# Two chains of blocks regrouped from {0} and {1, 2, 3, sample} to {0, 1} and {2, 3, sample}, with the expert passes between them reordered

## The chip, the cores and the metric

The kernel runs on one core of a Trainium2 chip. The metric is device time in microseconds (us), the median of several runs. TensorE does the matmuls (PE in the profile), VectorE the elementwise work, reductions and top-16 searches (DVE), ScalarE the activations and copies (ACT), GpSimd issues the gathers (POOL), SyncE issues the plain loads (SP).

## The reference

One decoder layer over 512 prompt tokens and 8 sample tokens, model width 1024, all in float32. What matters here is its order and its last part:

```python
h = x + W_out [retention heads | differential attention heads](norm(x) @ W_in)
h = h + CrossAttn(norm(h), memory K/V)              # 4 heads, 256 memory tokens
h = h + PEER(norm(h))                               # below
y = norm(h)

def peer_rows(xb, w_pq, sub_keys, peer_u, peer_v):  # 8 heads, top 16 of 128 x 128 experts
    q = (xb @ w_pq).reshape(n, 8, 2, 128)
    s = einsum('nhcd,hckd->nhck', q, sub_keys)      # 16 score rows of 128 for each token
    top_s, top_i = top_k(s, 16)
    best, pos = top_k(all 256 sums of the two halves, 16); g = softmax(best)
    a = gelu(einsum('nd,nhkd->nhk', xb, peer_u[idx]))   # U: 128 rows for each token
    return einsum('nhk,nhkd->nd', g * a, peer_v[idx])   # V: 128 rows for each token
```

Each token picks 128 of 16384 experts; each expert has a row of 1024 floats in `peer_u` and one in `peer_v`.

## The kernel before, in words

The prompt is four blocks (0 to 3) of 128 tokens; the 8 sample tokens are a fifth, small block (`SMP`). Up to the mixing heads all blocks are worked on together. From W_out on the work goes in two chains, `GROUPS`: a dense chain for group 0, then one for group 1. Each chain has the same stages, named by their weights: `mix` (W_out), `mq`, cross attention over the memory (`cross`), `mo`, and the router (`pq`, 16 score rows called x, with `top16` on DVE after each). A "job" is one block times 512 columns of a weight, 8 matmul steps. Chain 1 also holds the sample's cross attention over its own cache: eight key tiles (`mk`) on DVE and eight value tiles (`mv`) on PE.

The experts of one block are two passes. The U pass: 128 gathers (L594, each fetches one row of 4 KB for each of 128 tokens, 0.5 MB), and for each gather one dot product on DVE (`dot_products`, L1238), which frees its slot. The V pass: 128 gathers again, and for each of them four matmul instructions on PE (`expert_rows`, L1787), which free the slot and add up in two PSUM banks. Between them lie a gelu (ACT) and `row_weights` (DVE). Before the U pass `select_head` (DVE, eight for each block) finds the experts of a block; after each of its eight calls POOL may issue 16 more gathers of the U pass.

The order of gathers is written out in `ORDER` and POOL issues them in that order alone. Nine slots are free throughout; eight more lie in the weight buffers and can be used from the end of chain 1's router on. `plan_gathers` gives each gather its slot and the gather before it there, for whose use POOL waits.

Before the change the U pass and the V pass of block 0 lie inside chain 1: the stages call `expert_step(g, place)` at named places, and DVE's list `U_PLACES` and PE's list `V_PLACES` say where a step of 8 rows stands (16 steps each). Every engine is in order, so a step that waits for a row holds all that stands behind it. After chain 1 follows the tail: U1 V1 U2 V2, sample, U3 V3. In chain 1 the experts of block 1 are selected inside the router loop (`select_head(g, x // 2)`), those of 2, sample and 3 in the tail on DVE while PE does V passes.

Of the kernel before, what the change touches and what calls it, by code (L numbers as in the profile page):

```python
# [43 lines left out]
PH = 8  # L44
# [123 lines left out]
def used_through(kind, b):  # L168
# [4 lines left out]
          ("r3", 2560), ("ring", 3 * 2048), ("s", 1104), ("toe", 2048), ("g", 1024), ("t", 4096)]  # L173
# [12 lines left out]
GROUPS = ([0], list(range(1, NB)))  # L186
# [84 lines left out]
def build(nc, x_prompt, x_sample, mem_prompt, cache_diff_k, cache_diff_v, page_table, state_ret, cache_mem_k,  # L271
# [4 lines left out]
    with ExitStack() as ctx:  # L276
# [96 lines left out]
        N_MIX = TURN  # L373
        N_EV = {}
        n = TURN + 1
# [54 lines left out]
        TVF = [at("r2", 5120, NSUB * TOPK)] + [at("xtm", NSUB * TOPK * i, NSUB * TOPK) for i in range(NB - 1)]  # L430
        TIFB = [at("r2", 5376, NSUB * TOPK)] + [at("xtm", 1024 + NSUB * TOPK * i, NSUB * TOPK) for i in range(NB - 1)]
# [23 lines left out]
        IDXF = at("const", CO["decayT"][0] + NSEL, NSEL)  # L455
# [19 lines left out]
        def mtile_arrived(eng, n):  # L475
# [10 lines left out]
        assert len(U_PLACES) == len(V_PLACES) == NSEL // CHUNK  # L486
# [4 lines left out]
        def _(sp):  # L491
# [6 lines left out]
            for t, (name, c0, kind) in enumerate(WTILES):  # L498
# [22 lines left out]
                if kind == "mq1" and c0 == 0:  # L521
                    sp.wait_ge(s["xn_ready"], TURN + 2)
                    sp.dma_start(G, g_cross[0].partition_broadcast(P)).then_inc(s["gains_loaded"], 16)
                if kind in ("mo0", "mo1") and c0 == 0:
                    sp.wait_ge(s["xn_ready"], TURN + (1 if kind == "mo0" else 2 + len(GROUPS[1])))
# [11 lines left out]
                if kind == "pq0" and c0 == 0:  # L537
                    sp.wait_ge(s["co_taken"], 1)
# [21 lines left out]
        def _(pool):  # L560
# [36 lines left out]
            pool.wait_ge(s["mixed_turned"], NB - 1)  # L597
# [23 lines left out]
        def _(act):  # L621
# [144 lines left out]
            def mixed_copy(b):  # L766
                act.wait_ge(s["mixed_turned"], b)
# [3 lines left out]
            head_sqrt(0, 0, 1)  # L771
            xt_block(N_MIX, 0)
            head_sqrt(1, 1, NBLK)
# [9 lines left out]
            def keep_weights(b):  # L783
                act.wait_ge(s["w_turned"], b + 1)
                link(act.copy(WTS, PS[:, 7 if b == 0 else 4, P:2 * P]))
# [9 lines left out]
            def expert_step(g, place):  # L795

                if g and place == GELU_PLACE:
                    weight_gelu(0)
                if g and place == TURN_PLACE:
                    keep_weights(0)  # L800
                    spread(0, 0)
                if g and place in V_PLACES and place != V_PLACES[-1]:
                    spread(0, V_PLACES.index(place) + 1)
# [10 lines left out]
            for g, blocks in enumerate(GROUPS):  # L814
# [5 lines left out]
                if g == 0:  # L820
                    mixed_copy(1)
# [3 lines left out]
                if g == 0:  # L825
                    head_sqrt(2, SMP, NB)
# [67 lines left out]
            def rows_wanted(b):  # L894
                weight_gelu(b)
# [4 lines left out]
            gate_exp(1)  # L900
            rows_wanted(1)
# [13 lines left out]
        def _(dve):  # L915
# [304 lines left out]
            head_norm(0, 0, 1, SQ)  # L1220
# [25 lines left out]
            def expert_step(g, place):  # L1246

                for n in range(NSEL // CHUNK):
                    if g and place == U_PLACES[n]:
                        dot_products(0, CHUNK * n, CHUNK * n + CHUNK)  # L1250
                if g and place == GELU_PLACE:
                    row_weights(0)
# [26 lines left out]
            def select_head(b, h):  # L1279
# [36 lines left out]
                number = (sidx_row if b == SMP else IDXF)[0:r, h * TOPK:h * TOPK + TOPK]  # L1316
# [694 lines left out]
```

## Time and profile before

| what | value |
|---|---|
| median of 3 runs | 2325.94 us (2323.11 to 2328.35) |
| the profiled execution, its own time | 2343.9 us |
| its span in the trace | 2341.9 us, 17442 instructions |
| PE, DVE, POOL busy | 1517.6, 1393.7, 1213.6 us |
| chain 0 (group 0), first job of `mix` to the last selection | 502 to 671 us |
| chain 1 (group 1), first job to the last selection | 671 to 1258 us |
| tail | 1258 to 2342 us |
| gathers | 1040, 616.9 MB of the 726.2 MB moved |

Times in the rows are microseconds from the start of the span, "mean ns" excepted. A row of a timeline gives start, duration, engine, line, operation, what is written and read, how many instructions are merged in it, and in brackets how long the engine stood idle before it and what it waited for. Busy time of PE is modelled, so the starts say more than the sums.

### The profile page before, as it was taken

The page shows a single profiled execution, that of the slowest core. Times are in us where ns is not written, and L with a number is a line of the kernel's source. Part 1 is how long each engine was busy: PE and PEld are TensorE (multiplying, and loading weights), DVE is VectorE, ACT ScalarE, POOL GpSimd, SP SyncE. Part 2 cuts the span into 40 slices and gives each one's busy share as a digit, 9 for nine tenths or more (in the row PEclk, how much of TensorE's full clock was granted, in tenths as well). Part 3 has the DMA queues.
Part 4 walks back from the last instruction along what each step waited for, and adds up shares of the span by engine and source line. Part 5 has one row for each costly group of instructions (what it writes and reads, how often), then busy time and mean ns, then how long its engine had stood idle before and what let it go on. Part 6 is the DMA issues. An engine that isn't in the chain of part 4 may idle for free.

```text
span 2341.9 us, 17442 instructions
## 1 busy us (share of the span) xinstructions
PE 1517.6 (65%) x6048; PEld 667.2 (28%) x6048; DVE 1393.7 (60%) x3124; ACT 199.0 (8%) x440; POOL 1213.6 (52%) x1126
## 2 busy tenths in 40 slices
PE   6999498987664925888991003994005999000998
PEld 3444243554632512233551001221001222000222
DVE  2878942361877776411589889965988304788000
ACT  3124200012001101001100000000000000100000
POOL 0311202100126866333344777777777776877774
PEclk9999698969876956799996556997557997555999
DMA  7786538564548988977774999999999999899998
GB/s 265 278 303 217 186 139 329 188 230 162 189 143 339 335 329 310 393 274 278 273 296 130 337 364 385 409 409 393 398 360 382 409 409 358 313 371 378 400 409 334
DMA packets 208423, 726.18 MB, mean 310 GB/s; under 512 B 20192, under 2 KB 25056, under 8 KB 197968
## 3 DMA queue, kind: packets, MB, share of 16 engines
q0 software_dynamic: 160368, 616.91, 69.3%
q1 hardware_dynamic: 39776, 99.22, 11.4%
q10 hardware_dynamic: 8192, 8.95, 1.1%
q8 instruction: 48, 0.79, 0.1%
q14 instruction: 39, 0.32, 0.0%
HBM read 714.96 MB, written 10.04 MB: 310 GB/s over the span
## 4 chain that ended last, share of the span: by engine, by line
PE 48%; POOL 25%; DVE 10%; issue 8%; DMA 6%; ACT 2%; SPq 0%; ACTq 0%; POOLq 0%; DVEq 0%
POOL arena L594 25%; PE ps L1787 20%; PE ps L1570 15%; PE ps L1947 3%; DVE arena L925 3%; DMA arena<-in_peer_v,arena 3%; DMA arena<-in_peer_u,arena 2%; DVE arena L1238 1%; DMA arena<-in_cache_diff_v,arena 1%; PE ps L1531 1%; PE ps L1965 1%; PE ps L1677 1%; PE ps L1853 1%; ACT ps L636 1%; PE ps L1743 1%
## 5 line engine op out<-in xcount | busy, mean ns | idle before, releaser
L594 POOL DMA_INDIRECT arena<-in_peer_u,arena x520 | 629.5, 1211 | 425.7 <-issue 153.3
L1238 DVE CUSTOM_DVE_ANT_0 arena<-arena 128x1024 f32<-128x1024 f32 x512 | 618.1, 1225 | 105.1 <-DMA arena<-in_peer_u,arena 95.5
L594 POOL DMA_INDIRECT arena<-in_peer_v,arena x520 | 495.2, 952 | 285.2 <-PE ps L1787 167.7
L1787 PE MATMUL ps<-arena 128*32 128x512 f32 x2048 | 589.0, 619 | 8.8 <-DMA arena<-in_peer_v,arena 7.0
L1570 PE MATMUL ps<-arena 128*128 128x512 f32 x960 | 434.3, 608 | 7.9 <-ACT arena L646 5.1
L1778 PE MATMUL ps<-arena 128*128 128x128 f32 x4 | 1.9, 474 | 541.6 <-DVE arena L925 541.6
L1787 PEld LDWEIGHTS ps<-arena 128*32 128x32 f32 x2048 | 166.3, 112 | 425.6 <-issue 307.7
L1570 PEld LDWEIGHTS ps<-arena 128*128 128x128 f32 x960 | 182.7, 194 | 238.1 <-issue 229.9
L925 DVE TENSOR_TENSOR arena<-arena,ps 128x512 f32<-128x512 f32 (+6 forms) x59 | 48.9, 830 | 291.6 <-PE ps L1787 165.8
L925 DVE TENSOR_TENSOR arena<-arena 128x256 f32<-128x256 f32 (+7 forms) x339 | 196.9, 608 | 21.1 <-DMA arena<-in_state_ret 6.7
L1778 PEld LDWEIGHTS ps<-arena 128*128 128x128 f32 x4 | 0.7, 182 | 544.6 <-DVE arena L925 544.6
L585 POOL DMA_INDIRECT arena<-in_cache_diff_k,arena x32 | 45.2, 1411 | 178.5 <-DVE arena L983 139.3
L1947 PE MATMUL ps<-arena 128*128 128x128 f32 (+1 forms) x512 | 128.7, 411 | 1.2 <-DVE arena L1436 0.8
L925 DVE TENSOR_TENSOR arena<-ps,arena 128x512 f32<-128x512 f32 (+2 forms) x56 | 32.9, 610 | 138.2 <-PE ps L1680 39.4
L1947 PEld LDWEIGHTS ps<-arena 128*128 128x128 f32 x512 | 86.0, 215 | 40.0 <-issue 7.0
L1326 DVE CAST arena<-ps 128x128 uint32<-128x128 f32 x4 | 1.1, 273 | 157.5 <-PE ps L1774 157.5
L585 POOL DMA_INDIRECT arena<-in_cache_diff_v,arena x32 | 31.8, 994 | 120.9 <-PE ps L1677 109.7
L1531 PE MATMUL ps<-arena 128*128 128x128 f32 (+1 forms) x224 | 35.9, 324 | 71.9 <-DVE arena L934 63.9
L983 DVE TENSOR_REDUCE arena<-arena 128x32 f32<-128x2048 f32 x32 | 73.2, 2287 | 1.1
L792 ACT COPY arena<-arena 128x8 f32<-128x8 f32 x64 | 12.7, 204 | 544.0 <-PE ps L1787 543.8
L1531 PEld LDWEIGHTS ps<-arena 128*128 128x128 f32 (+1 forms) x224 | 31.6, 176 | 76.8 <-DVE arena L934 47.9
L659 ACT ACTIVATE arena<-ps 128x512 f32<-128x512 f32 x36 | 21.5, 597 | 303.7 <-PE ps L1570 303.6
(228 smaller groups left out, 1281.7 us busy)
## 6 DMA issues: line engine op xcount, KB each, us to landing
arena<-in_w_pq SPq DMA_DIRECT2D x8, 2048.0 KB, 15.2
arena<-in_w_in SPq DMA_DIRECT2D x7, 2048.0 KB, 10.8
arena<-in_peer_u,arena POOLq DMA_INDIRECT x520, 6.3
arena<-in_peer_v,arena POOLq DMA_INDIRECT x520, 8.8
arena<-in_w_out SPq DMA_DIRECT2D x4, 2048.0 KB, 8.6
arena<-in_w_mq SPq DMA_DIRECT2D x4, 2048.0 KB, 13.4
arena<-in_w_mo SPq DMA_DIRECT2D x4, 2048.0 KB, 14.0
arena<-in_cache_mem_k SPq DMA_DIRECT2D x8, 1024.0 KB, 8.0
```

Source lines behind the costliest of these rows:

```text
L585: pool.indirect_dma_start(SLOT[TILE_SLOT[n][0]], None, k_rows if kind == "k" else v_rows, bass.IndirectOffsetOnAxis(kv_idx[:, b * GRP + g: ...
L594: return pool.indirect_dma_start(slot, None, table[0], bass.IndirectOffsetOnAxis(idx.bitcast(U32), 0))
L636: last = act.activation(junk[0:r, :], src, ACT.Square, accum_out=ss[stage][0:r, u:u + 1])
L925: return dve.tensor_tensor(out, a, b, op)
L983: dve.tensor_reduce(S[:, 128 * b + 32 * g:128 * b + 32 * g + 32], SLOT[TILE_SLOT[n][0]].rearrange("p (x d) -> p x d", d=DH), AX.X, ALU.add ...
L1238: dve.tensor_tensor_reduce(row, row, QR[:, b, :], 1.0, 0.0, ALU.mult, ALU.add, DOTS[:, k:k + 1]).then_inc(s["u_used"], 1)
L1531: last = pe.transpose(tb[:, P * k:P * k + r], c, ident[0:r, 0:r])
L1570: last = pe.matmul(PS[0:r, PSUM_JOB + j % 2, :], xt[:, k, P * u:P * u + r], W[t % 2][:, k, :], start=(k == 0), stop=(k == KD - 1))
L1677: last = pe.matmul(PS[32 * j:32 * j + 32, 6, :], S[:, c0:c0 + 32], SLOT[TILE_SLOT[n][0]][:, 512 * j:512 * j + 512], start=(g == 0), stop=( ...
L1743: last = pe.matmul(PS[0:DB, 6, P * h:P * h + P], RQM[:, h, b, :], SLOT[TILE_SLOT[n][0]][:, P * h:P * h + P], start=False, stop=(b == DB - ...
L1787: last = pe.matmul(PS[32 * j:32 * j + 32, 6 + half, :], window(n, i, j), row[:, 512 * half:512 * half + 512], start=(n == 0 and i == 0), s ...
L1947: last = pe.matmul(PS[:, 4 + x % 2, 0:tokens], W[t % 2][:, k, P * (x % 4):P * (x % 4) + P], XT[:, k, first:first + tokens], start=(k == 0) ...
```

## The change

The groups become blocks 0, 1 and blocks 2, 3, sample. In chain 0 everything is done for two blocks; the router of chain 0 selects the experts of block 0 as before, and those of block 1 are selected by DVE at places of chain 1 (`HEAD_PLACES`). In chain 1 DVE gets the U passes of block 0 and of block 1 (32 steps of 8 dots); PE gets no V steps there. After chain 1 come V0, V1, U2, V2, sample, U3, V3. Since there are now two blocks in flight, the second block gets its own places for top-16 results and numbers.

```diff
-ORDER = [("u", 0), ("v", 0), ("u", 1), ("v", 1), ("u", 2), ("v", 2), ("u", SMP), ("v", SMP), ("u", 3), ("v", 3)]
+ORDER = [("u", 0), ("u", 1), ("v", 0), ("v", 1), ("u", 2), ("v", 2), ("u", SMP), ("v", SMP), ("u", 3), ("v", 3)]
...
-        if (kind, b) == ("u", 1):
+        if (kind, b) == ("v", 0):
             i = 0
         for k in range(DB if b == SMP else P):
-            slot = i % (9 if b == 0 else 17)
+            slot = i % (9 if (kind, b) in (("u", 0), ("u", 1)) else 17)
...
-GROUPS = ([0], list(range(1, NB)))
+GROUPS = ([0, 1], [2, 3, SMP])
+FIRST = len(GROUPS[0])
...
-        U_PLACES = ([("mix", i) for i in (0, 2, 4, 5, 6)] + [("mq", i) for i in (0, 1, 2, 4, 5, 6)]
-                    + [("cross", b) for b in (1, 2, 2, 3, 4)])
-        V_PLACES = ([("mk", b) for b in (1, 3, 5, 7)] + [("mv", b) for b in (2, 5)] + [("mo", i) for i in (0, 2, 4, 6)]
-                    + [("router", x) for x in (0, 2, 4, 6, 8, 10)])
-        GELU_PLACE, TURN_PLACE = ("cross", 4), ("mk", 0)
+        U_PLACES = ([("mix", i) for i in (1, 2, 3, 4, 5)] + [("mq", i) for i in range(6)] + [("cross", b) for b in (2, 3, 4)]
+                    + [("mk", b) for b in (0, 2, 4, 6)] + [("mv", b) for b in (0, 1, 2, 4, 5, 6)]
+                    + [("mo", i) for i in (0, 1, 3, 4, 5)] + [("router", x) for x in (1, 3, 5)])
+        U_STEPS = NSEL // CHUNK
+        GELU_PLACES = [("mk", 3), ("router", 7)]
+        HEAD_PLACES = [("mix", i) for i in range(6)] + [("mq", i) for i in range(2)]
+        GATE_PLACES = [("mq", i) for i in (2, 3, 5)]
...
-            head_norm(0, 0, 1, SQ)
+            for b in GROUPS[0]:
+                head_norm(b, b, b + 1, SQ)
...
             def expert_step(g, place):                       # DVE
-                for n in range(NSEL // CHUNK):
-                    if g and place == U_PLACES[n]:
-                        dot_products(0, CHUNK * n, CHUNK * n + CHUNK)
-                if g and place == GELU_PLACE:
-                    row_weights(0)
+                if g and place in HEAD_PLACES:
+                    select_head(1, HEAD_PLACES.index(place))
+                if g and place == GATE_PLACES[0]:
+                    gate_args(1)
+                    for x in WX:
+                        dve.memset(x, 0.0)
+                if g and place == GATE_PLACES[2]:
+                    gates(1)
+                if g and place in GELU_PLACES:
+                    row_weights(GELU_PLACES.index(place))
+                if g and place in U_PLACES:
+                    b, n = divmod(U_PLACES.index(place), U_STEPS)
+                    dot_products(b, CHUNK * n, CHUNK * n + CHUNK)
...
-                    if x % 2:
-                        dve.wait_ge(s["rs_taken"], NSUB * g + x + 1)
-                        select_head(g, x // 2)
+                    if g == 0 and x % 2:
+                        dve.wait_ge(s["rs_taken"], x + 1)
+                        select_head(0, x // 2)
...
-            add_expert_rows(0)
-            gate_args(1)
             turned_numbers(1)
-            dot_products(1, 0, NSEL)
-            gates(1)
-            row_weights(1)
+            dve.wait_ge(s["rs_taken"], 2 * NSUB)
             for h in range(PH):
                 select_head(2, h)
...
             gate_args(SMP)
+            add_expert_rows(0)
             turned_numbers(2)
...
-            def expert_step(g, place):                       # PE
-                if g and place == TURN_PLACE:
-                    weights_turned(0)
-                if g and place in V_PLACES:
-                    expert_rows(0, V_PLACES.index(place))
...
-            for b in range(1, NBLK):
-                numbers_turned(b)
+            numbers_turned(1)
+            for b in range(NBLK):
+                if b == 1:
+                    numbers_turned(2)
                 if b == 3:
+                    numbers_turned(3)
...
-                pe.wait_ge(s["y_ready"], PICKS.index(b))
+                if b:
+                    pe.wait_ge(s["y_ready"], PICKS.index(b))
                 for n in range(NSEL // CHUNK):
                     expert_rows(b, n)
```

The parts left out move buffers and waits along: the second block's top-16 results lie beside the first's, its numbers in a region of 128 columns of their own, ScalarE and SyncE wait for the counts that two blocks give.

## Rows read from the trace of the kernel before

**Rows 1.** Busy time by stage in the tail: PE, PEld, DVE, ACT, POOL, clock, DMA share, GB/s.
```profile
1441.00:1607.00 166.00, 164.97 (x513) 46.25 (x513) 115.49 (x483) 6.34 (x21) 125.72 (x133) 0.99 1.03 409
1607.00:1783.00 176.00, 0.28 (x2) 0.14 (x1) 159.15 (x263) 0.31 (x1) 138.22 (x125) 0.51 0.99 378
```

**Rows 2.** Timeline of PE, the two V passes of blocks 1 (its first piece) and 2.
```profile
1441.42 83.06 PE L1787 MATMUL ps<-arena 128*32 128x512 f32 x260 [0.64 <-issue]
...
1783.97 164.70 PE L1787 MATMUL ps<-arena 128*32 128x512 f32 x512
```

**Rows 3.** Timeline of PE in chain 0 and at the start of chain 1.
```profile
499.24 1.97 PE L1531 MATMUL ps<-arena 128*128 128x128 f32 x8 [6.36 <-DVE arena L925]
...
545.43 3.73 PE L1835 MATMUL ps<-arena 128*128 128x256 f32 x16 [1.12 <-ACT arena L646]
...
563.79 14.03 PE L1570 MATMUL ps<-arena 128*128 128x512 f32 x32 [1.11 <-ACT arena L646]
...
671.00 22.28 PE L1570 MATMUL ps<-arena 128*128 128x512 f32 x48
```

**Rows 4.** Timeline of DVE in chain 0: head norm, then the router.
```profile
493.63 1.30 DVE L925 TENSOR_TENSOR arena<-arena 128x512 f32<-128x512 f32 x2
...
613.62 0.29 DVE L1257 MAX8 arena<-ps 128x8 f32<-128x128 f32 x1
...
616.92 0.43 DVE L925 TENSOR_TENSOR arena<-arena 128x256 f32<-128x256 f32 x1
...
623.12 0.29 DVE L1257 MAX8 arena<-ps 128x8 f32<-128x128 f32 x1
```

**Rows 5.** Timeline of DVE in chain 1's router: top 16 of three blocks.
```profile
1229.57 0.69 DVE L1257 MAX8 arena<-ps 128x8 f32<-128x128 f32 x3
...
1233.54 0.68 DVE L1257 MAX8 arena<-ps 128x8 f32<-128x128 f32 x3
```

**Rows 6.** Timeline of DVE in chain 1, from mq to the key tiles.
```profile
758.92 1.21 DVE L1238 CUSTOM_DVE_ANT_0 arena<-arena 128x1024 f32<-128x1024 f32 x1
...
773.25 1.23 DVE L1238 CUSTOM_DVE_ANT_0 arena<-arena 128x1024 f32<-128x1024 f32 x1 [0.50 <-DMA arena<-in_peer_u,arena]
...
837.06 1.23 DVE L1238 CUSTOM_DVE_ANT_0 arena<-arena 128x1024 f32<-128x1024 f32 x1
...
859.44 0.18 DVE L1381 RECIPROCAL arena<-arena 128x4 f32<-128x4 f32 x1 [9.18 <-PE ps L1853]
...
915.38 2.28 DVE L925 TENSOR_TENSOR arena<-arena,ps 128x2048 f32<-128x2048 f32 x1
...
919.90 2.28 DVE L925 TENSOR_TENSOR arena<-arena,ps 128x2048 f32<-128x2048 f32 x1
```

**Rows 7.** Timeline of POOL: one gather each in chain 1 (U), chain 1 (V), tail (U).
```profile
697.40 1.99 POOL L594 DMA_INDIRECT arena<-in_peer_u,arena  x1 [0.30 <-issue]
...
1172.98 0.93 POOL L594 DMA_INDIRECT arena<-in_peer_v,arena  x1 [0.31 <-issue]
...
1643.15 0.97 POOL L594 DMA_INDIRECT arena<-in_peer_u,arena  x1 [0.30 <-issue]
```

**Rows 8.** Timeline of DVE in chain 1, from the sample's softmax to the router.
```profile
974.28 0.22 DVE L1399 TENSOR_REDUCE arena<-arena 128x32 f32<-128x64 f32 x1
...
984.23 0.69 DVE L925 TENSOR_TENSOR arena<-ps,arena 128x512 f32<-128x512 f32 x1 [2.06 <-PE ps L1894]
...
1024.33 0.69 DVE L925 TENSOR_TENSOR arena<-ps,arena 128x512 f32<-128x512 f32 x1 [0.29 <-PE ps L1894]
...
1039.39 0.69 DVE L925 TENSOR_TENSOR arena<-arena,ps 128x512 f32<-128x512 f32 x1 [10.45 <-PE ps L1570]
...
1106.89 4.86 DVE L934 SCALAR_TENSOR_TENSOR arena<-arena 128x1024 f32<-128x1024 f32 x4 [0.88 <-ACT arena L641]
```

**Rows 9.** Timeline of PE in chain 1's router: one x of 392 columns.
```profile
1225.62 5.54 PE L1947 MATMUL ps<-arena 128*128 128x392 f32 x16
```

More of the change, by code:

```diff
@@ L429, in build @@
         JUNK = at("ring", 0, 1024)
-        TVF = [at("r2", 5120, NSUB * TOPK)] + [at("xtm", NSUB * TOPK * i, NSUB * TOPK) for i in range(NB - 1)]
-        TIFB = [at("r2", 5376, NSUB * TOPK)] + [at("xtm", 1024 + NSUB * TOPK * i, NSUB * TOPK) for i in range(NB - 1)]
+        TVF = ([at("r2", 5120 + 512 * i, NSUB * TOPK) for i in range(FIRST)]
+               + [at("xtm", NSUB * TOPK * i, NSUB * TOPK) for i in range(NB - FIRST)])
+        TIFB = ([at("r2", 5376 + 512 * i, NSUB * TOPK) for i in range(FIRST)]
+                + [at("xtm", 1024 + NSUB * TOPK * i, NSUB * TOPK) for i in range(NB - FIRST)])
         TV = [x.rearrange("p (x k) -> p x k", x=NSUB) for x in TVF]
@@ L454, in build @@
         DOTS = at("const", CO["decayT"][0], NSEL)
-        IDXF = at("const", CO["decayT"][0] + NSEL, NSEL)
+        IDXF = [at("const", CO["decayT"][0] + NSEL, NSEL), at("numbers", 0, NSEL)]
         IDXT = [at("const", CO["decayT"][0] + 2 * NSEL + P * i, P) for i in range(2)]
@@ L795, in expert_step @@
             def expert_step(g, place):
-                if g and place == GELU_PLACE:
-                    weight_gelu(0)
-                if g and place == TURN_PLACE:
[L800 to L803, printed above, removed]
+                if g and place == GATE_PLACES[1]:
+                    gate_exp(1)
+                if g and place in GELU_PLACES:
+                    weight_gelu(GELU_PLACES.index(place))
             def keep_sample_scores(x):
@@ L894, in rows_wanted @@
             def rows_wanted(b):
-                weight_gelu(b)
+                if b not in GROUPS[0]:
+                    weight_gelu(b)
                 keep_weights(b)
@@ L898, in rows_wanted @@
                     spread(b, n)
-            gate_exp(1)
-            rows_wanted(1)
+            for b in GROUPS[0]:
+                rows_wanted(b)
             gate_exp(2)
@@ L1218, in head_norm @@
                        ).then_inc(s["mix_ready"], 1)
-            head_norm(0, 0, 1, SQ)
+            for b in GROUPS[0]:
+                head_norm(b, b, b + 1, SQ)
             def residual(kind, g):
@@ L1454, in _ @@
                     gate_args(0)
-                    for x in WX:
-                        dve.memset(x, 0.0)
                     turned_numbers(0)
@@ L1764, in mixed_aside @@
                 last.then_inc(s["mixed_turned"], 1)
-            pe.wait_ge(s["mix_ready"], 1)
-            turn(N_MIX, mixed_pieces(0), ROWS[0])
+            for b in GROUPS[0]:
+                pe.wait_ge(s["mix_ready"], b + 1)
+                turn(TURN + b, mixed_pieces(b), ROWS[b])
             def xt_ready(n):
@@ L1789, in expert_rows @@
                         last.then_inc(s["v_used"], 1)
-            def expert_step(g, place):
-                if g and place == TURN_PLACE:
-                    weights_turned(0)
-                if g and place in V_PLACES:
-                    expert_rows(0, V_PLACES.index(place))
-            xt_ready(N_MIX + 1)
+            xt_ready(TURN + FIRST)
             for g, blocks in enumerate(GROUPS):
@@ L1855, in _ @@
                         last.then_inc(s["co_ready"], 1)
-                    expert_step(g, ("cross", st))
                 if g:
@@ L1909, in _ @@
                 xt_ready(N_EV["o", blocks[-1]] + 1)
-                jobs(f"mo{g}", lambda i: expert_step(g, ("mo", i)))
+                jobs(f"mo{g}")
                 if g == 0:
@@ L1914, in _ @@
                 for i, b in enumerate(blocks):
-                    pe.wait_ge(s["xn_ready"], TURN + (2 + len(blocks) if g else 1) + i + 1)
+                    pe.wait_ge(s["xn_ready"], TURN + (2 * FIRST if g else 0) + len(blocks) + i + 1)
                     turn(N_EV["ffn", b], pieces(QR[:, b, :], ROWS[b]), ROWS[b])
@@ L1951, in _ @@
                         router_scores(x - 1)
-                    expert_step(g, ("router", x))
                 router_scores(NSUB - 1)
```

59 lines of the change are left out of this document (28 added, 31 removed).

## The prediction, made before the change was run

> **What bounds the kernel now.** I read the busy time by stage first. In the tail one resource or the other is always full: in a V pass PE is busy 165 of 166 us while the DMA engines move 409 GB/s, in a U pass PE does nothing, DVE is busy 159 of 176 us and the DMA share is 0.99 [rows 1]. A V pass takes PE 164.7 us [rows 2], a U pass 176 us for 128 gathers, 1.375 us each [rows 1]. So the tail is a string of passes that can't be squeezed much, and its end is set by when the first of them can start.
>
> Ahead of the tail nothing is full all the time. The timelines show a relay of PE, DVE and ACT in chain 0 [rows 3, 4] and in chain 1 [rows 6, 8], in which one engine's step waits for the other's. There the question is only how long the relay is. I therefore price the change as three lengths: chain 0, chain 1, tail.
>
> **Chain 0 becomes longer, by about 84 us.** It now carries two blocks, and it is a relay without slack, so what a second block adds on the engine that holds the relay counts in full.
> - `mix`, `mq`, `mo`: two more jobs each. Two jobs take 14.03 us [rows 3]; three stages make 42.
> - Head norm: the first block's runs on DVE from 493.63 [rows 4] to PE's turn of its result at 499.24 [rows 3]. A second one follows before the jobs may start: 5.6.
> - Cross attention: one block takes 18.4 us from its scores at 545.43 to the first `mo` job at 563.79 [rows 3]. A second block overlaps in part. Bounds 3.7 (its scores alone) and 18.4 (no overlap); I take 10, since its scores and maxima fit under the first block's exponentials and the rest does not.
> - Router: DVE holds it. Two top-16 searches of one block take 616.92 - 613.62 = 3.30, so 1.65 for an x, and the selection 623.12 - 616.92 = 6.20 [rows 4]. Three blocks take 1233.54 - 1229.57 = 3.97 for an x [rows 5], so each further block costs 1.16. Sixteen x: 18.6. The selection of block 1 isn't done here.
> - Norms, squares, turns of a second block at two stages: about 8, my estimate (a norm of one block is 4.86 / 4 = 1.2 [rows 8], and some three such steps lie one after another at each stage).
>
> Sum 84.2, bounds 75 to 95. Chain 1 starts at 671 + 84 = 755. SyncE's weight loads keep their order; a weight tile is now used by two jobs, 14 us, so they have more time than before.
>
> **Chain 1, stage by stage.** V steps leave PE (16 steps), 16 U steps come to DVE, and so do the eight selections of block 1, which were under PE's router work and now stand in `mix` and `mq`. With one block less, PE's jobs become fewer, but DVE holds nearly every stage. A dot from a filled slot costs 1.15 us: twelve of them run from 758.92 to 773.25, half a us of wait included [rows 6]. When the nine slots are used up, dots come as slowly as gathers: the next 36 run from 773.25 to 838.3, 1.82 us each [rows 6]. For dots with no other DVE work in between I take twelve at 1.15 after a pause and the rest at 1.82 where weights or cache tiles are loaded too (`mq`, `mv`), 1.6 elsewhere (between 1.375 and 1.82). Where 6 us or more of other DVE work lies before each step, all at 1.15.
>
> From the first job of `mix`:
> - `mix`: first job to first residual 7.2, as at `mo`; six residuals about 6; six selections 37.2; 5 steps of 8 dots 46. Sum 96.4. PE's six jobs (about 32) lie under it.
> - Norm of three blocks, to the first `mq` step: 4.86 x 3 / 4 [rows 8] and 3 for inversion and turn: 6.6.
> - `mq`: two selections 12.4, gate pieces 2, 20 dots at 1.15 and 28 at 1.82: 88.4. PE's jobs and the scores of block 2 lie under it.
> - Cross: 8 dots at 1.82, a wait of 9.2 for PE's values as at 859.44 [rows 6], 8 dots at 1.15, 4 at 1.15 and 4 at 1.82, DVE's own 5.5: 50.4.
> - Key tiles: eight at 919.90 - 915.38 = 4.52 [rows 6], 32 dots at 1.15, one short refill of 5: 78.
> - Softmax of the sample: 984.23 - 974.28 = 10 [rows 8].
> - Value tiles: 12 dots at 1.15, 36 at 1.82, seven products of 0.69: 84.1. Before, PE's V steps stood here and it took 40 us from 984.23 to 1024.33 [rows 8].
> - To the first `mo` residual: 1039.39 - 1024.33 = 15.1 [rows 8]; then 12 dots at 1.15 and 28 at 1.6, residuals 4.7: 63.3. PE's jobs lie under it.
> - Norm: 4.86 x 3 / 4 and about 4: 8.
> - Router: PE's x is 5.54 us for 392 columns [rows 9], so 3.73 for 264, with scores about 4.5. Lead of two x: 9. The first six x belong to DVE: six searches of two blocks at 2.81 and three steps of dots, 27.6: 44.5. The last ten belong to PE, two of them ready: 36, and a last search 2.8.
> - Numbers and weights turned, first V matmul: 4.
>
> Sum: 96.4 + 6.6 + 88.4 + 50.4 + 78 + 10 + 84.1 + 78.4 + 8 + 92.3 + 4 = 597. Both ends: if the 104 dots that wait for gathers (64 at 1.82 in `mq` and `mv`, 12 in cross, 28 in `mo`) come at the tail's 1.375, 40 us less; if at 2.29, the pace of POOL while dots run back to back (1.99 and 0.30 of idle [rows 7]), 55 more.
>
> **The tail** starts with V0 where it started with U1. V0 is 164.7 of PE [rows 2]. Its first rows are gathered while the router ends, into slots that the last U1 dots free. DVE's selections of block 2 and the sample lay in V1 and now lie in V0; DVE was busy 115 of 166 us there [rows 1], so they fit. Between V0 and V1 about 5: the sum of V0 must be added and the numbers turned by DVE before PE's next weights. From V1's first matmul at 1441.42 [rows 2] to the end at 2341.9 nothing changes: 900.5.
>
> **Sum.** 671 + 84 + 597 + 164.7 + 5 + 900.5 = 2422, against a span of 2341.9: 80 us more. The profiled execution took 2343.9, 0.8% over the median of the runs, so I set the difference against the median: 2326 + 80 = 2406 us, 3.4% slower. In words: chain 0 pays 84 at once; chain 1 gets back only little, since the V steps that leave it were PE's and DVE has to do 128 dots more; the tail gains some 12.
>
> **A rule to weigh.** A gather beside back-to-back dots takes POOL 1.99 us, one beside searches or matmuls 0.93; but 0.97 also when dots come 1.28 apart in the tail [rows 7]. The Trainium skill, SBUF — State Buffer, section "SBUF: two separate sides", says that GpSimd shares a port pair with VectorE, held as a lock for a whole instruction, so that gathers issued from GpSimd starve for descriptors meanwhile. The trace agrees in part: not every dot holds POOL up. By that rule alone every waiting dot would come at the slow pace, which is my third rival.
>
> **The rivals.**
> 1. The dots fill DVE's idle time (the other side). If no dot of chain 1 waited, and the waits of 9.2, 10 and 8 were filled with dots as well, chain 1 would be DVE's own work: 256 dots 294, selections 50, key tiles 36, searches 45, residuals, norms and products some 37, and 20 that no dot can fill: 482. Then 2307, 35 us less: 2291 us. It turns faster where chain 1 is under 512 us. For it: DVE did idle in chain 1 [rows 6, 8]. Against it: the steps stand behind the chain's step of their place, and DVE is in order, so a wait ahead of a place stays; and nine slots can't be refilled quickly enough.
> 2. Half of that: dots come at 1.15 nearly everywhere, but the waits stay. Chain 1 about 515, no change that can be measured: 2326 us.
> 3. The lock: all 104 waiting dots at 2.29, 55 us more than my sum: 2461 us. For it 1.99 us [rows 7]; against it that twelve dots at a time start from filled slots and that the pace of 1.82 was measured with such gathers in it.
> 4. PE's clock. It was granted 0.51 in a stage without matmuls and 0.99 in a V pass [rows 1], so 1.2 and 2.4 GHz. Without V steps PE idles more; if the last ten x of the router run at the lower level, they take some 36 us more: 2442 us.
>
> **How the numbers follow.** What a measurement of this kernel can tell from no change is about 0.2%, 4.7 us. My forecast 0.66 (own range 2366 to 2440, the ends of the dots' pace and of chain 0), rival 1 0.12, rival 2 0.08 (0.06 of it within 0.2%, the rest shared), rival 3 0.07, rival 4 0.07. Faster 0.13, same 0.06, slower 0.81. The range of 8 in 10 is 2340 to 2445: it leaves out rivals 1 and 2 and the upper end of 3.
>
> **What would show it.** Right: the first `mix` job of chain 1 at about 755 instead of 671; the first gather some 80 us later; in chain 1 dots waiting for `in_peer_u`, above all in `mq` and among the value tiles, and PE idle there; V0's first matmul near 1352; V0 and V1 165 us each at 409 GB/s, and 900 us from V1's first matmul to the end. Wrong: chain 1 under 512 us, a U pass of chain 1 without waits, or a tail that is shorter than 1065 us because selections or gathers of block 2 had been late before.

## The result, and the profile after

The changed kernel takes 2369.94 us (median of 4 runs, 2363.69 to 2380.74), the kernel before 2327.14 (4 runs, 2323.11 to 2347.59). The ratio is 1.0171, 95% interval 1.0101 to 1.0241: slower by 1.7%, some 43 us. The profiled execution of after took 2363.69 us with a span of 2361.5, so against the span of the trace before only 19.6 us show; another execution of before, below, has a span of 2330.8, which makes it 30.7. Seventeen later executions of before have a median of 2335.81 (2317.98 to 2351.13). The experiments below are single executions except one, so of their totals a difference of some 15 us says little; the first job of the second chain repeats within 7 us in all traces of either order.

Four points cut the span: the first `mix` matmul of the second chain, the router's last matmul there, V1's first matmul, the end. For after, by line (count, shortest/median/longest in ns, first and last start in us): jobs, router, then the passes V0 to V3.

```profile
L1576 PE MATMUL ps<-arena x128: 590/592/1194, 757.6 to 891.1; 128*128 128x512 f32 x128
...
L1945 PE MATMUL ps<-arena x256: 383/385/810, 1229.4 to 1318.3; 128*128 128x264 f32 x128
...
L1796 PE MATMUL ps<-arena x512: 589/593/1063, 1326.5 to 1481.9; 128*32 128x512 f32 x171
...
L1796 PE MATMUL ps<-arena x512: 588/593/1061, 1485.0 to 1645.6; 128*32 128x512 f32 x171
...
L1796 PE MATMUL ps<-arena x512: 589/593/1062, 1813.6 to 1976.2; 128*32 128x512 f32 x171
...
L1796 PE MATMUL ps<-arena x512: 589/593/1062, 2189.4 to 2352.5; 128*32 128x512 f32 x171
```

And the router of before, whose first job [rows 3] and V passes [rows 2] stand above:

```profile
L1947 PE MATMUL ps<-arena x256: 490/492/597, 1114.8 to 1237.1; 128*128 128x392 f32 x128
```

| part | before | after | difference |
|---|---|---|---|
| to the second chain's first job | 671.0 | 757.6 | +86.6 |
| from there to the router's last matmul (the stretch) | 566.1 | 560.7 | -5.4 |
| from there to V1's first matmul | 204.3 | 166.7 | -37.6 |
| V1's first matmul to the end | 900.5 | 876.5 | -24.0 |
| span | 2341.9 | 2361.5 | +19.6 |

So the second chain, though it has lost a block and all V steps, is as long as before. Busy time by stage of after (the columns of [rows 1]): the router, V0, V1, U2.

```profile
1230.00:1326.00 96.00, 80.61 (x354) 62.67 (x352) 72.12 (x308) 11.41 (x35) 38.60 (x32) 0.91 0.63 226
1326.00:1483.00 157.00, 155.12 (x513) 42.80 (x513) 115.89 (x484) 3.42 (x17) 115.67 (x122) 0.98 0.99 391
1483.00:1646.00 163.00, 161.28 (x513) 45.43 (x513) 1.35 (x3) 6.51 (x21) 123.03 (x132) 0.99 1.03 409
1646.00:1813.00 167.00, 0.71 (x2) 0.18 (x1) 159.52 (x264) 0.34 (x2) 128.61 (x127) 0.51 1.03 409
```

VectorE's selections (115.89 us) now lie beside V0; beside V1 it does 1.35 us. U2 takes 167 us at 409 GB/s, where [rows 1] had 176 at 378. Busy time in the whole stretch, before and after, and VectorE's waits for gathered rows in it (total, times, longest):

```profile
671.00:1237.00 566.00, 432.62 (x1948) 211.64 (x1948) 321.12 (x816) 57.30 (x129) 296.84 (x260) 0.86 0.81 303
757.00:1319.00 562.00, 286.08 (x1244) 158.65 (x1244) 456.09 (x1006) 44.34 (x97) 346.58 (x261) 0.70 0.83 305
```

```profile
DVE arena L1238 <- DMA arena<-in_peer_u,arena: 34.0, 38, 2.9
DVE arena L1241 <- DMA arena<-in_peer_u,arena: 36.4, 31, 3.5
```

VectorE is busy 456 of 562 us where it was busy 321 of 566, and PE 286 where it was 433. The 256 dots of after wait 36.4 us for rows in all, against 294 us of dots at 1.15. And two stretches of before, just behind its router (columns of [rows 1]): U1's gathers have hardly begun, 115 and 235 GB/s. POOL issues four when PE's router ends, waits 18.8 us until the first dots, which stand behind the last selections, free slots, and then takes 1.99 us for a gather beside dots that run back to back. From the router's last matmul U1's first dot takes 22.8 us (1259.9) and V1 another 181.5; V0 starts after 8.2 and V1 158.5 later. This makes the 37.6.

```profile
1240.00:1270.00 30.00, 0.47 (x1) 0.18 (x1) 29.10 (x106) 2.95 (x4) 9.64 (x7) 0.57 0.34 115
1270.00:1300.00 30.00, 0.00 (x0) 0.00 (x0) 26.98 (x47) 0.00 (x0) 25.43 (x15) 0.50 0.76 235
```

### The profile page after: what moved, and what is told of

It is laid out like the page before. It is cut to its first block, busy times and chain, and to the rows that moved or that the text cites. A ratio compares the mean times of both kernels' runs of the same rounds, so it can differ in the third digit from the quotient of the medians.

```text
span 2361.5 us, 17450 instructions
## 1 busy us (share of the span) xinstructions
PE 1592.6 (67%) x6048; PEld 698.6 (30%) x6048; DVE 1385.5 (59%) x3131; ACT 197.8 (8%) x440; POOL 1206.1 (51%) x1126
## 4 chain that ended last, share of the span: by engine, by line
PE 49%; POOL 18%; DVE 16%; issue 8%; DMA 7%; ACT 2%; ACTq 0%; SPq 0%; DVEq 0%; POOLq 0%
PE ps L1796 23%; POOL arena L598 18%; PE ps L1576 14%; DVE arena L1241 5%; DVE arena L927 4%; DMA arena<-in_peer_u,arena 3%; PE ps L1945 2%; DMA arena<-in_peer_v,arena 2%; PE ps L1965 1%; DMA arena<-in_cache_diff_v,arena 1%; PE ps L1537 1%; PE ps L1683 1%; PE ps L1854 1%; ACT arena L650 1%; PE ps L1749 1%
## 5 line engine op out<-in xcount | busy, mean ns | idle before, releaser
L598 POOL DMA_INDIRECT arena<-in_peer_u,arena x520 | 625.0, 1202 | 542.2 <-DVE arena L1241 186.7
L1796 PE MATMUL ps<-arena 128*32 128x512 f32 x2048 | 641.8, 613 | 4.1 <-DMA arena<-in_peer_v,arena 1.9
L1796 PEld LDWEIGHTS ps<-arena 128*32 128x32 f32 x2048 | 179.9, 111 | 463.2 <-issue 339.6
L1576 PEld LDWEIGHTS ps<-arena 128*128 128x128 f32 x960 | 183.4, 195 | 255.1 <-issue 247.2
L927 DVE TENSOR_TENSOR arena<-arena 128x256 f32<-128x256 f32 (+8 forms) x341 | 197.1, 604 | 21.4 <-DMA arena<-in_state_ret 6.9
L1945 PE MATMUL ps<-arena 128*128 128x256 f32 (+1 forms) x512 | 128.4, 407 | 1.1 <-DVE arena L1447 0.8
L1537 PE MATMUL ps<-arena 128*128 128x128 f32 (+1 forms) x232 | 37.3, 324 | 114.0 <-DVE arena L936 99.1
L1945 PEld LDWEIGHTS ps<-arena 128*128 128x128 f32 x512 | 101.0, 202 | 21.8 <-issue 3.5
L1787 PEld LDWEIGHTS ps<-arena 128*128 128x128 f32 x4 | 0.7, 171 | 343.4 <-DVE arena L927 336.9
L1865 PE MATMUL ps<-arena 8*128 8x512 f32 x32 | 29.8, 1091 | 48.2 <-DVE arena L1406 41.8
```

Source lines behind the costliest of these rows:

```text
L598: return pool.indirect_dma_start(slot, None, table[0], bass.IndirectOffsetOnAxis(idx.bitcast(U32), 0))
L927: return dve.tensor_tensor(out, a, b, op)
L1537: last = pe.transpose(tb[:, P * k:P * k + r], c, ident[0:r, 0:r])
L1576: last = pe.matmul(PS[0:r, PSUM_JOB + j % 2, :], xt[:, k, P * u:P * u + r], W[t % 2][:, k, :], start=(k == 0), stop=(k == KD - 1))
L1796: last = pe.matmul(PS[32 * j:32 * j + 32, 6 + half, :], window(n, i, j), row[:, 512 * half:512 * half + 512], start=(n == 0 and i == 0), s ...
L1865: last = pe.matmul(PS[:, 2 * (b % 2) + i, :], sel[0:DB, b, :], QR[0:DB, SMP, 512 * i:512 * i + 512], start=True, stop=True)
```

## The experiments

### Before again

The kernel before, nothing changed.

> The kernel before, unchanged, in another profiled execution. The part from V1's first matmul to the end took 900.5 us in the profile of before and 876.5 us in that of after, though the change alters nothing in it. Theory: the U passes' pace differs from one execution to the next, so another execution of before has U passes of 165 to 182 us and this part at 875 to 900, and the stages up to the end of the second chain (671 and 770 us) repeat within 5 us. Rival: the part is shorter because of the change; then before shows 898 to 903 again.

2332.8 us, span 2330.8. By line, jobs, router, V1, V2, V3:

```profile
L1570 PE MATMUL ps<-arena x192: 590/592/1062, 670.6 to 800.8; 128*128 128x512 f32 x192
...
L1947 PE MATMUL ps<-arena x256: 490/492/598, 1109.5 to 1232.1; 128*128 128x392 f32 x128
...
L1787 PE MATMUL ps<-arena x512: 589/593/1062, 1435.1 to 1599.7; 128*32 128x512 f32 x171
...
L1787 PE MATMUL ps<-arena x512: 589/593/1063, 1779.8 to 1943.4; 128*32 128x512 f32 x171
...
L1787 PE MATMUL ps<-arena x512: 589/593/1062, 2159.2 to 2321.8; 128*32 128x512 f32 x171
```

The stretch repeats within 5 us (561.5 against 566.1). From V1 to the end it is 895.7: in the theory's range, at its upper end, and 2 us under the rival's. Of the 24 us 4.8 have gone, but U2 (1599.7 to 1779.8) is no faster than before's. One execution more doesn't tell chance from the change; the question goes to the two experiments on U2's pass below.

### Dots that wait for no row

The gathers of U0 behind the ninth and all of U1 are left out; the dots read the query.

```diff
+                    if left_out("u", b, k):
+                        dve.wait_ge(s["u_used"], P * b + k - 8)
+                        dve.tensor_tensor_reduce(row, QR[:, b, :], QR[:, b, :], ...)
+                        continue
                     dve.tensor_tensor_reduce(row, row, QR[:, b, :], ...)
```

> The changed kernel with the U rows of blocks 0 and 1 gathered for the first nine tokens' numbers alone; all 256 dot products stay, but those after the ninth read the block's own query twice in place of a gathered row, and wait for no transfer. Its outputs are therefore not the reference's. Second chain now: 569 us from the first mix matmul to V0's first (757.6 to 1326.5), with 36.4 us of VectorE waiting for gathered rows. Theory (VectorE's own work sets the chain): only that waiting goes, 569 - 36 = 533 us, V0's first matmul at 1290, total about 2330. Rival (the transfers set it: the chain's DMA share is 0.63 to 1.0, and the gathers delay weights and memory tiles too): the chain falls by over 80 us, to under 490, total under 2285.

```profile
L1597 PE MATMUL ps<-arena x128: 590/592/1193, 756.1 to 889.2; 128*128 128x512 f32 x128
...
L1817 PE MATMUL ps<-arena x494: 589/593/1064, 1280.3 to 1429.7; 128*32 128x512 f32 x165
```

From the first job to V0's first matmul 524.2 us, total 2319.2. The 247 gathers are gone with all that they do to other transfers, and the chain is 45 us shorter: 36 of waiting and 9 more. The rival's 80 didn't come. In after the second chain is held by VectorE's own work (busy 456 of 562 us), not by the supply of rows.

### Both chains bare

In after neither gathers nor dots of U0 and U1 (memsets of one column in their places); in before neither U0's dots nor V0's gathers, nine of U0's gathers only, and short matmuls for V0's.

```diff
-                    dot_products(b, CHUNK * n, CHUNK * n + CHUNK)
+                    for k in range(CHUNK * n, CHUNK * n + CHUNK):
+                        dve.memset(DOTS[:, k:k + 1], 0.0).then_inc(s["u_used"], 1)
```

> The changed kernel with neither the gathers of U0 and U1 nor their 256 dot products; the dots' places hold tiny memsets. The selections of block 1 stay in the second chain. It shows what the second chain of two blocks and the sample takes bare. Theory (VectorE sets the chain): the 301 us of dots and the 36 of waiting go, less what PE and the transfers then set; 569 falls to 270 to 350 us, total 2065 to 2145. Rival (transfers of weights and memory tiles or PE set much of it): it stays over 400 us.

> The kernel before without U0's dots and gathers and with V0's matmuls cut to eight short ones a step, without its gathers: the second chain of three blocks and the sample, bare. It took 770 us with them (671.0 to 1441.4). Theory (the moved block costs about the same 85 us in either chain, and the loss is that U1's dots cost the second chain far more than V0's matmuls did): bare 430 to 500 us, so 85 to 110 more than e3's chain less its 50 us of selections moved from elsewhere; total about 2000 to 2070. Rival (a block is cheap in the second chain, since its stages overlap, and dear in the first): the bare chain is within 40 us of e3's.

The theory of the first text came true (322.2 us to V0's first matmul, total 2124.1). The second text's numbers didn't: its 770 us run to V1's first matmul and so hold U1's pass, which this kernel keeps, and its forecasts of the chain (430 to 500) and of the total (2000 to 2070, measured 2179.6) are too low for that reason. The stretch to the router's last matmul can be compared. First the changed kernel without dots:

```profile
L1593 PE MATMUL ps<-arena x192: 590/592/1222, 754.3 to 983.0; 128*128 128x512 f32 x192
...
L1962 PE MATMUL ps<-arena x256: 383/385/491, 998.0 to 1068.3; 128*128 128x264 f32 x128
```

Then the kernel before without them:

```profile
L1588 PE MATMUL ps<-arena x192: 590/592/1062, 675.8 to 781.2; 128*128 128x512 f32 x192
...
L1970 PE MATMUL ps<-arena x256: 490/492/597, 970.7 to 1074.7; 128*128 128x392 f32 x128
```

314.0 and 398.9 us. Bare, the second chain loses 84.9 us with the block, and the first gains 86.6 (78.5 between these two executions, which start the second chain at 754.3 and 675.8): without the experts' passes the regrouping is even within some 6 us. Both bare chains still hold the selections of block 1. What is lost is lost on the experts: U0 and V0 cost before's stretch 566.1 - 398.9 = 167.2, U0 and U1 cost after's 560.7 - 314.0 = 246.7.

### One pass of the two

Before without V0 alone, and after without U1 alone (edits as above, for one block).

> The kernel before with U0's dots and gathers, but V0's gathers left out and its matmuls cut to eight short ones a step. From the first mix matmul of the second chain to the router's last took 566.6 us in before (671.0 to 1237.6) and 399.3 without U0's dots and without V0 (675.8 to 1075.2): 167 for both. Theory (V0's steps are PE's, and lie mostly where VectorE holds the chain): V0's share is under 50, the chain 517 to 560. Rival (a row costs the chain the same in either pass, by its transfer): half of 167, the chain near 483.

> The changed kernel without U1's gathers and dots (tiny memsets in their places); U0's stay. The same stretch took 561.1 us with all 256 dots (757.6 to 1318.7) and 314.5 without any (754.3 to 1068.7). Theory (each dot counts on VectorE wherever it lies): half of the 247 goes, 425 to 450. Rival (the places of U1, among key and value tiles and in the router, are fuller than those of U0, with transfers at a share of 0.9 and more): U1 takes 150 or more of the 247, 410 or less.

Before without V0, total 2251.0:

```profile
L1587 PE MATMUL ps<-arena x192: 590/592/1061, 670.1 to 802.9; 128*128 128x512 f32 x192
...
L1968 PE MATMUL ps<-arena x256: 490/492/597, 1056.7 to 1160.7; 128*128 128x392 f32 x128
```

After without U1, total 2246.6:

```profile
L1596 PE MATMUL ps<-arena x128: 590/592/1191, 756.1 to 889.5; 128*128 128x512 f32 x128
...
L1965 PE MATMUL ps<-arena x256: 382/385/492, 1126.3 to 1196.7; 128*128 128x264 f32 x128
```

| in the stretch | before | after |
|---|---|---|
| bare | 398.9 | 314.0 |
| U0's 128 dots | 490.6 - 398.9 = 91.7 | 440.6 - 314.0 = 126.6 |
| the other pass | V0: 566.1 - 490.6 = 75.5 | U1: 560.7 - 440.6 = 120.1 |

My theory on V0 fell: V0's rows were not nearly free on PE, they cost 75.5 us, near the rival's half. U1 costs as forecast, 0.94 us a dot. And a third thing shows that neither text had: the same 128 dots of U0 cost 34.9 us more in after. (U0 is measured without the other pass and the other pass beside U0; the other order was not run.)

Where this comes from stands in the same traces. Before bare, before without V0, after bare, after without U1 (columns of [rows 1]), and VectorE's waits for rows in the second and the fourth:

```profile
675.00:1075.00 400.00, 352.98 (x1693) 192.38 (x1693) 167.99 (x669) 57.27 (x129) 12.34 (x13) 0.90 0.29 104
670.00:1161.00 491.00, 360.52 (x1693) 195.98 (x1693) 316.04 (x793) 57.36 (x129) 180.60 (x132) 0.82 0.58 212
754.00:1069.00 315.00, 260.06 (x1244) 150.04 (x1244) 161.90 (x748) 44.72 (x97) 12.29 (x13) 0.85 0.37 132
756.00:1197.00 441.00, 264.23 (x1242) 151.92 (x1243) 308.95 (x875) 44.34 (x96) 176.29 (x132) 0.75 0.66 236
```

```profile
DVE arena L1255 <- DMA arena<-in_peer_u,arena: 34.5, 37, 3.3
DVE arena L1257 <- DMA arena<-in_peer_u,arena: 15.6, 10, 3.6
```

| VectorE in the stretch | busy | waits for rows | other idle time |
|---|---|---|---|
| before, bare | 168.0 | 0 | 232.0 |
| before, U0 alone | 316.0 | 34.5 | 140.5 |
| before, U0 and V0 | 321.1 | 34.0 | 210.9 |
| after, bare | 161.9 | 0 | 153.1 |
| after, U0 alone | 309.0 | 15.6 | 116.5 |
| after, U0 and U1 | 456.1 | 36.4 | 69.5 |

U0's dots are 147 to 148 us of work in either kernel. In before they fill 91.5 us of VectorE's other idle time, above all a wait of 59.9 us for the scores of the cross attention, behind PE's `mq` jobs, that goes to nothing; in after they fill 36.6. That is the 34.9, less some row waits. V0 adds next to nothing to VectorE's work (5) but 70 us to its idle time: it waits longer for PE, whose rows stand in front of the results that it needs (the residuals 65.8 us for 52.8, the value tiles 37.3 for 18.7, the router's scores 30.8 for 18.1).

### Block 1's selections

Once moved as a lump behind the first chain, once replaced by copies of block 0's numbers and gates.

```diff
-                if g and place in HEAD_PLACES:
-                    select_head(1, HEAD_PLACES.index(place))
...
                     gates(0)
+                    for h in range(PH):
+                        select_head(1, h)
```

> The changed kernel with block 1's eight selections taken out of the second chain's mix and mq jobs and made by VectorE at the first chain's end, behind block 0's gates. Block 0's dots cost the second chain 126.5 us in the changed kernel (440.95 with U0's alone, 314.5 bare) and 91.3 in before (490.6 and 399.3). Theory (the selections stand beside U0's dots on VectorE in the mix jobs and both count in full): the first mix job of the second chain comes at about 757 still, or a little later, since only POOL's gathers and PE's own work precede it, and the stretch to the router's end falls from 561 to 515 to 530. Rival (the chain is shorter, so it hides less of the dots whatever lies beside them): over 545.

```profile
L1576 PE MATMUL ps<-arena x128: 590/592/1219, 758.5 to 916.2; 128*128 128x512 f32 x128
...
L1945 PE MATMUL ps<-arena x256: 383/385/811, 1250.2 to 1339.2; 128*128 128x264 f32 x128
```

580.7 us, total 2396.9: the theory missed, and though the rival's "over 545" came, it was not for its reason. The lump still stands on VectorE ahead of the residual of the first `mix` job (809.3, in after 766.8), inside the stretch; and the dots, with no selections between them, wait 59.9 us for rows in place of 36.4. It only showed that eight selections in one piece are worse than the places that the change gave them. So they were taken out:

> The changed kernel without block 1's eight selections: three short copies of block 0's numbers and gates stand in each one's place (so the outputs are not the reference's), and the places of all dots and gathers stay. With block 1's selections moved as a lump of some 48 us to the front of the second chain, the stretch from its first mix matmul to the router's end grew from 561 to 581, so without the lump 533. Theory (the selections beside U0's dots cost the chain about 28 of their 48 us, which is most of the 35 by which U0's dots cost more than in before): 528 to 540. Rival (they lie in waits, and the shorter chain alone makes the dots dearer): over 553.

```profile
L1580 PE MATMUL ps<-arena x128: 590/592/1222, 756.2 to 872.8; 128*128 128x512 f32 x128
...
L1949 PE MATMUL ps<-arena x256: 383/385/809, 1205.4 to 1292.9; 128*128 128x264 f32 x128
```

```profile
756.00:1293.00 537.00, 286.27 (x1240) 157.27 (x1241) 413.63 (x851) 44.21 (x96) 346.62 (x260) 0.72 0.85 319
```

```profile
DVE arena L1241 <- DMA arena<-in_peer_u,arena: 52.5, 53, 3.0
```

536.7 us, in the theory's range: the selections cost the full chain 24.0. VectorE does 42.5 us less, but its waits for rows grow from 36.4 to 52.5, since the slots had refilled while it selected: in after no dot waits in the `mix` jobs, here they do from the sixteenth on. The 24.0 are not a share of the 34.9, as the theory had it, for the bare chain of after holds the selections too, and they hold it up there: behind its `mix` jobs PE waits 20.1 us for VectorE's norm, while VectorE makes selections without a pause (PE's row, of after without dots):

```profile
807.96 4.62 PE L1554 MATMUL ps<-arena 128*128 128x128 f32 x24 [20.12 <-DVE arena L952]
```

Whether the selections or the block that left took the idle time that U0's dots fill in before, no run separates; a bare chain without selections was not run.

### V0 in the router

V0's first four (or eight) steps on PE inside the second chain's router, their gathers behind U1's (or among them).

```diff
+V_PLACES = [("router", x) for x in (7, 9, 11, 13)]
...
                     if x >= 1:
                         router_scores(x - 1)
+                    expert_step(g, ("router", x))
```

> The changed kernel with the first four of V0's sixteen steps done by PE in the second chain's router, at x = 7, 9, 11 and 13, where the DMA share is 0.63, PE busy 80.6 of 96 us and VectorE 72.1. The gathers of these 32 rows follow U1's last. Theory (the router has room for transfers): the pass of V0 that is left is 12 / 16 of 156, so 39 less; the router grows by 5 to 20, since four steps are 24 us of PE at before's 6 a step; total 2335 to 2355. Rival (the router has no room): it grows by 40 and the total stays at 2364 to 2370.

> The same with eight of V0's steps, at every second x of the router from 0, beside U1's last three steps at x = 1, 3 and 5. Theory: 78 less of V0's pass; 88 rows in the router at 1.28 us a row (what the passes of the tail take) are 113 us of transfers in place of 24 rows' 31, so the router grows from 92 to about 125; total 2310 to 2335. Rival (PE is the bound there: 80.6 us busy and 48 more): the router takes 130 or more, total 2335 to 2350.

With four steps, 2366.4 us; router, V2 and V3:

```profile
1230.00:1344.00 114.00, 96.38 (x469) 65.84 (x469) 66.08 (x273) 11.14 (x34) 63.92 (x57) 0.91 0.79 292
```

```profile
L1823 PE MATMUL ps<-arena x512: 589/593/1062, 1796.4 to 1958.8; 128*32 128x512 f32 x171
...
L1823 PE MATMUL ps<-arena x512: 588/593/1062, 2191.5 to 2355.3; 128*32 128x512 f32 x171
```

The router is 25 us longer (114.0 against 88.9), between the two texts' growths, V2 starts 17 us earlier than in after, and the pass of the sample and U3 then takes 19 us more and eats it. The total is in the rival's range. But this pass is the longest of all fourteen traces here (232.0 us from V2's end to V3's first matmul), and that of after the shortest (212.7; the other twelve 214.9 to 224.2), so one execution can't decide between the texts. With eight steps, 2398.9 us; router, the rest of V0, and what follows it:

```profile
1226.00:1392.00 166.00, 144.36 (x600) 74.86 (x599) 66.46 (x273) 11.90 (x39) 91.32 (x85) 0.92 0.82 295
1392.00:1475.00 83.00, 82.45 (x266) 23.16 (x265) 78.45 (x357) 2.02 (x11) 63.06 (x66) 1.00 1.02 406
1475.00:1522.00 47.00, 0.84 (x3) 0.32 (x2) 43.33 (x163) 0.25 (x1) 8.79 (x10) 0.55 0.38 152
```

PE is busy 144 of 166 us in the router, so it is the bound there, as the rival said, and the total is worse than both forecasts: PE then waits 47 us for V1 (2.5 in after), because the rest of V0 is too short to cover VectorE's selections of block 2 and the sample, behind which block 2's numbers come. Eight steps in the router cost 77 and save 74 of V0, and the 47 come on top.

### When block 2's numbers are turned

In before PE turns block 2's numbers behind V1, in after ahead of it. One line was moved in each kernel, in after with a wait that goes with it.

```diff
 # after, numbers late
-                if b == 1:
+                if b == 2:
                     numbers_turned(2)
-                if b in GROUPS[0]:
-                    pe.wait_ge(s["idxt_ready"], b + 2)
+                if b in GROUPS[0]:
+                    pe.wait_ge(s["idxt_ready"], 2)
 # before, numbers early
-                numbers_turned(b)
+                if b != 2:
+                    numbers_turned(b)
                     expert_rows(b, n)
+                    if b == 1 and n == 12:
+                        numbers_turned(2)
```

> The changed kernel with PE turning block 2's numbers behind V1, as before does, in place of ahead of V1. In all executions of the changed order U2's pass (V1's last matmul to V2's first) took 165 to 167.5 us; in before's order 175.8 to 179.5, and 166.9 once. Theory (VectorE waits 44 us for these numbers behind V1, finds all prefetched rows landed, takes them back to back, and gathers that are issued beside its dots take 1.99 us in place of 0.97): U2's pass takes 174 to 180 us here, total 2370 to 2380. Rival (the two kernels' passes differ for another reason): 165 to 168 again.

> The kernel before with one line moved: PE turns block 2's numbers behind the thirteenth of V1's sixteen steps, in place of behind V1, so that VectorE, done with its selections some 44 us before V1 ends, no longer waits for them. Theory: U2's first dots run as their rows land, the pass takes 167 in place of 177 us, and the kernel is 8 to 12 us faster than before, ratio 0.995 to 0.997. Rival (the pace of the pass is set by chance, or by something behind it): ratio 0.999 to 1.001.

After with late numbers, 2370.1 us; V1 and V2:

```profile
L1796 PE MATMUL ps<-arena x504: 589/593/619, 1483.7 to 1644.2; 128*32 128x512 f32 x168
...
L1796 PE MATMUL ps<-arena x512: 589/593/1062, 1811.9 to 1974.4; 128*32 128x512 f32 x171
```

167.7 us from V1's last start to V2's first, as in after (168.0): here the rival was right, though the first nine dots do run back to back and four gathers beside them take 1.99 us. Before with early numbers took 2326.27 us (12 runs) against 2335.81 (17 runs), ratio 0.9957, interval 0.9934 to 0.9981. V1 and V2, then VectorE (start, length, what it waited for):

```profile
L1787 PE MATMUL ps<-arena x512: 589/593/1062, 1432.9 to 1598.4; 128*32 128x512 f32 x171
...
L1787 PE MATMUL ps<-arena x512: 589/593/1062, 1766.1 to 1928.6; 128*32 128x512 f32 x171
```

```profile
1568.55 0.29 DVE L1326 CAST arena<-ps 128x128 uint32<-128x128 f32 x1 [13.92 <-PE ps L1774]
1598.33 1.23 DVE L1238 CUSTOM_DVE_ANT_0 arena<-arena 128x1024 f32<-128x1024 f32 x1 [29.48 <-DMA arena<-in_peer_u,arena]
```

The numbers are there at 1568.55, the dots then wait for rows and take each as it lands, and U2's pass is 167.7 us where the two executions of before had 177.7 and 180.1. Over the traces of all kernels here: with early numbers the gap between the two V passes was 165 to 168 us in 9 of 9, with late ones 176 to 180 in three (before twice, and before bare) and 167 in two. The three slow passes have 16 to 22 gathers of more than 1.4 us, from the start to the end; the two fast ones with late numbers have 9 and 10, of before with early numbers and after 6. So late numbers seem to make the slow pace possible, they don't force it; that the step matters is shown in the kernel before, by the medians, and not in after. Of the kernels that leave nothing out this one, before with one line moved, is the fastest.

## Why the prediction was right, and which terms were off

Right in sign and in its main cause: chain 0 pays for the second block in full, and the second chain gets nothing back, because VectorE holds it and has 128 dots more. The size was too high. It forecast 80 us, the runs give 43 by the medians, 24 to 56 by the interval; 2370 us lies 4 us inside the lower end of its own range. No lucky errors cancel: the first term is 3 us low, every other one high, 61 us in all against the profiled execution of after. That one was 6 us faster than its kernel's median and that of before 17 slower, so of these 61 some 23 are the choice of executions.

- **Chain 0, +84 forecast, +86.6 measured.** A relay takes a second block in full.
- **Chain 1, 597 forecast to V0's first matmul, 569 measured.** The reason stands (VectorE holds the chain, with 128 dots more), and the runs without row waits and without dots show it. Mis-sized is the waiting for rows: 76 dots at 1.82, 28 at 1.6 and the refill of 5 are 76 x 0.67 + 28 x 0.45 + 5 = 68.5 us; the trace has 36.4. Stage by stage the timeline of after agrees with the forecast within 4 us, but for cross attention (944.6 to 986.1, 41.5 us for 50.4; 8.0 of waiting priced, none there) and the value tiles (1073.1 to 1143.8, 70.7 for 84.1; 24.1 priced, 7.7 there), where most dots came 1.15 to 1.28 us apart rather than 1.82.
- **"The V steps that leave it were PE's"**, as the reason why the chain gets back little: this half of the reason was wrong. They give back 75.5 us of the stretch, since VectorE waited for PE behind them. What takes it all is the other half: 120.1 for U1's dots and 34.9 for U0's, which find less idle time to fill. -84.9 - 75.5 + 120.1 + 34.9 = -5.4: that is where the block's 85 us went. The forecast's number doesn't rest on the wrong half, as it was summed by stages.
- **V0, 164.7 and a gap of 5 forecast.** V0's first to V1's first matmul are 158.5 (1326.5 to 1485.0): 156.0 and a gap of 2.5. The pass was priced like one of before; but 17 of its rows had been asked for before its first matmul, against 6 of V1's in before.
- **"From V1 ... to the end nothing changes: 900.5"** was wrong by 24 (19 against the second execution of before): U2's pass 10, the sample's and U3's 7.5, V1 4 (161 against 165), V2, V3 and the end 2.4. The diff also turns block 2's numbers ahead of V1, a step that the prediction didn't price; in before it is worth 10 us, in after the one execution without it lost nothing, so U2's part is not shown to be its doing. The 7.5 are chance as far as the traces go: the same pass takes 215.2 to 220.2 us in five traces in before's order and 212.7 to 232.0 in nine in after's. V1's part is not explained.
- **Rivals.** 1 and 2 needed chains of 482 and 515 us, and even without any wait for a row it was 524. 3: a gather of the second chain takes POOL 1.35 us on average and 1.99 beside back-to-back dots, but the dots didn't wait at that pace. The Trainium skill, SBUF — State Buffer, section "SBUF: two separate sides", has GpSimd starve while VectorE holds the port pair that they share; the traces agree beside dots taken back to back (1.99 us a gather) and not beside dots that come as their rows land (mean 1.03 us in after's U2). 4: the clock granted in the router was 0.91, near its upper level of 2.4 GHz.

```profile
L598 POOL DMA_INDIRECT arena<-in_peer_u,arena x247 | 333.6, 1350 | 255.6 <-DVE arena L1241 186.7 <-issue 68.9
```

POOL stood idle 186.7 us until dots freed slots, while the dots waited 36.4 us for rows: the supply was mostly ahead.

## What to carry to other kernels

Price filler work by the engine that holds the stage it is put into, and measure it by taking it out: here a V row cost its chain 0.59 us, a U dot of one and the same pass 0.72 or 0.99, as it found 91 or 37 us of VectorE's idle time to fill. Without the filler a block moved between two chains was worth some 85 us in both; the filler decided. And read a diff for steps that merely change places on an in-order engine: turning the numbers earlier was a detail of this change, and it alone made the kernel before 0.4% faster.

## What the runs showed of the hardware

- U2's pass of gathers, with dots 1.28 us apart from the first on, each as its row lands, ran at 404 to 410 GB/s in nine traces. Where the first eight or nine dots found their rows landed and ran 1.15 us apart, it fell to 370 to 379 in three traces and not in two others (399 and 408). POOL's mean for a gather was 1.03 us in after's U2 and 1.12 in before's, of which these are the rows (after, before). What tips it is open.

```profile
L598 POOL DMA_INDIRECT arena<-in_peer_u,arena x115 | 118.1, 1027 | 35.0 <-issue 34.4 <-PE ps L1796 0.6
```

```profile
L594 POOL DMA_INDIRECT arena<-in_peer_u,arena x119 | 132.7, 1115 | 36.3 <-issue 36.3
```

- A router with the DMA share at 0.63 and 15 us of PE free had little room for V rows: 32 of them made it 25 us longer, 64 made it 77 (PE busy 96 of 114 and 144 of 166 us, DMA share 0.79 and 0.82).
